# Forty products without a reader in the key half of an attention's ring

### Which function is being tuned?

```python
def _run_layer(x, c, pos, attend, w_ada, ...):
    ...
    h = _rmsnorm(x, g_norm_mix) * (1.0 + sc1) + sh1
    proj = h @ w_in
    qa, ka, va, fa, qb, kb, vb = jnp.split(proj, list(SPLITS), axis=-1)
    ...
    oa, ob, states = attend(qa, ka, va, lf, qb, kb, vb)
    merged = jnp.concatenate([_rmsnorm(oa...), _rmsnorm(ob...)], axis=-1) @ w_o
    x = x + gt1 * merged
    h2 = _rmsnorm(x, g_norm_ffn) * (1.0 + sc2) + sh2
    x = x + gt2 * _moe(h2, w_router, e_bias, w_gate, w_up, w_down, ws_gate, ws_up, ws_down)

def attend_prompt(qa, ka, va, lf, qb, kb, vb):
    oa = _fox_prompt(qa, ka, va, lf)
    ob = _dilated_prompt(qb, kb, vb)
    ...

def attend_sample(qa, ka, va, lf, qb, kb, vb, l=l):
    oa = _fox_decode(qa, ka, va, lf, cache_k_a[l], cache_v_a[l], cache_lf_a[l], page_table)
    ob, wk, wv = _dilated_decode(qb, kb, vb, cache_win_k[l], cache_win_v[l])
    ...
```

### What does the change do?

Ahead of each of the twenty key items, before its waits, TensorE does two products of 128x128 by 128x512. They read the identity matrix and a piece of the prompt's values, and write PSUM bank 7, which nothing reads before the first value item overwrites it.

```diff
+            def keep_busy():
+
+                for _ in range(2):
+                    mm(pb[7][:, :], lhsT=ident, rhs=v[:, 0, 0:W], start=True, stop=True)
+
             def score_item(i):
                 kind, g, n = ITEMS[i]
+                keep_busy()
                 for half in range(2):
                     pe.wait_ge(ring_in[i % RING][half], landed(i))
```

### What did one profiled run look like?

How to read it: one execution, slowest core, us unless ns; L and a number is a source line. 1 busy time by engine, 2 the same in 40 slices (tenths; PEclk the granted TensorE clock), 3 DMA queues, 4 the chain that set the end, 5 groups by cost and what they waited for, 6 DMA issues and landing times.

```text
span 1276.3 us, 20474 instructions
## 1 busy us (share of the span) xinstructions
PE 1111.2 (87%) x7112; PEld 546.7 (43%) x7112; DVE 562.8 (44%) x1614; ACT 238.2 (19%) x544; POOL 250.0 (20%) x296
## 2 busy tenths in 40 slices
PE   3999999977787888999989999888888988888992
PEld 1677875433453335455444343333333433333440
DVE  2356476134454342234754554334443434443435
ACT  3132343122334144012101010001000101000100
POOL 0200000042423230000012233222122222222221
PEclk9899999998899796999999999889999989998996
DMA  9979999999999899999599999999999999999965
GB/s 370 421 308 339 377 361 349 332 345 381 341 363 387 318 363 402 396 351 367 241 355 338 343 385 379 406 387 394 394 399 397 389 396 394 399 403 373 379 172 158
DMA packets 91673, 457.92 MB, mean 359 GB/s; under 512 B 14864, under 2 KB 15408, under 8 KB 66864
## 3 DMA queue, kind: packets, MB, share of 16 engines
q1 hardware_dynamic: 59728, 347.84, 69.2%
q0 software_dynamic: 27472, 81.48, 20.5%
q10 hardware_dynamic: 4368, 27.27, 5.8%
HBM read 432.02 MB, written 103.63 MB: 420 GB/s over the span
## 4 chain that ended last, share of the span: by engine, by line
PE 69%; DMA 12%; issue 6%; DVE 6%; SPq 5%; ACT 1%; POOLq 0%; DVEq 0%
PE banks L783 22%; PE banks L807 11%; PE banks L1817 8%; DMA reg_w<-in_w_down 6%; PE banks L615 4%; PE banks L1807 4%; PE banks L770 3%; SPq L1643 2%; PE banks L677 2%; DVE reg_s L2075 2%; DMA reg_w<-in_cache_k 2%; SPq L1644 2%; PE banks L1984 1%; PE banks L1942 1%; PE banks L704 1%
## 5 line engine op out<-in xcount | busy, mean ns | idle before, releaser
L783 PE MATMUL banks<-reg_q,reg_w 128*32 128x512 f32 (+2 forms) x896 | 211.7, 637 | 21.0 <-issue 18.5
L1204 DVE SCALAR_TENSOR_TENSOR reg_w<-banks,small,reg_w 128x256 f32<-128x256 f32 x44 | 21.3, 484 | 272.9 <-ACT reg_w L1413 272.9
L807 PE MATMUL banks<-reg_q,reg_w 128*32 128x512 f32 (+2 forms) x584 | 132.5, 620 | 6.8 <-issue 6.3
L1567 POOL DMA_INDIRECT routed_sum<-reg_w,sidx x76 | 108.3, 1425 | 138.3 <-DMA routed_sum<-reg_w,sidx 63.2
L783 PEld LDWEIGHTS banks<-reg_q,reg_w 128*32 128x32 f32 (+2 forms) x896 | 69.1, 134 | 125.7 <-issue 124.9
L1563 POOL DMA_INDIRECT reg_w<-h_rows,gidx x44 | 46.2, 1049 | 370.2 <-DVE gidx L1164 334.7
L1413 ACT ACTIVATE reg_w<-banks 128x256 f32<-128x256 f32 x44 | 16.9, 385 | 538.5 <-PE banks L783 538.5
L783 PE MATMUL banks<-spare,reg_w 128*32 128x512 f32 (+2 forms) x320 | 102.2, 605 | 3.6 <-issue 3.6
L783 PE MATMUL banks<-reg_s,reg_w 128*32 128x512 f32 (+1 forms) x384 | 89.3, 625 | 9.8 <-issue 9.0
L783 PE MATMUL banks<-hT,reg_w 128*32 128x512 f32 (+2 forms) x384 | 89.7, 617 | 6.8 <-issue 6.8
L1817 PE MATMUL banks<-hT,reg_q 128*128 128x260 f32 x384 | 89.6, 393 | 3.9 <-DVE spare L2041 2.3
(11 more groups left out here) (382 smaller groups left out, 1617.4 us busy)
## 6 DMA issues: line engine op xcount, KB each, us to landing
reg_q<-in_w_gate_up SPq DMA_DIRECT2D x33, 2048.0 KB, 34.4
reg_q<-in_w_down SPq DMA_DIRECT2D x33, 1024.0 KB, 33.2
out_win_k_s<-in_win_k SPq DMA_DIRECT2D x8, 3968.0 KB
out_win_v_s<-in_win_v ACTq DMA_DIRECT2D x6, 3968.0 KB
reg_w<-in_w_ada SPq DMA_DIRECT2D x11, 2048.0 KB, 11.8
hT<-in_w_gate_up SPq DMA_DIRECT2D x11, 2048.0 KB, 33.3
spare<-in_w_gate_up SPq DMA_DIRECT2D x10, 2048.0 KB, 37.1
reg_s<-in_w_gate_up SPq DMA_DIRECT2D x10, 2048.0 KB, 35.8
```

What stands on the lines that cost most here:

```text
L783: last = mm(pb[j % 2][of, :], lhsT=xT[:, j % 2, k, of], rhs=wgu[LOAD[p] % NBUF][:, k, :], start=(k == 0), stop=(k == KC - 1))
L807: last = mm(pb[6 + hh][of, :], lhsT=aT[:, j % 2, c, of], rhs=down_w(LOAD[p] % NBUF, c, hh), start=(c == 0), stop=(c == 1))
L1567: nc.gpsimd.indirect_dma_start(rsum[n], bass.IndirectOffsetOnAxis(ap=idx[0:of.stop - of.start, :], axis=0), y[of, u, :], None, bounds_chec ...
```

### How long did it take before?

| what | value |
|---|---|
| time, median of 3 runs | 1277.45 us (1274.41 to 1281.79) |
| time of the profiled execution | 1278.37 us |
| its span | 1276.3 us |
| TensorE matmul busy | 1111.2 us (87%), 7112 instructions |
| VectorE busy | 562.8 us (44%) |
| ScalarE busy | 238.2 us (19%) |
| GpSimd busy | 250.0 us (20%) |
| mean granted TensorE clock | 0.944 of full speed |
| DMA moved | 457.92 MB, mean 359 GB/s |

### Did it help?

The kernel needs nearly the same time, 0.43% more.

The kernel with the products takes 1284.80 us, the median of 19 runs (1277.47 to 1290.17), against 1279.35 us for the kernel before in the same series (1274.41 to 1284.24). The ratio is 1.0043 with a 95% interval of 1.0029 to 1.0057: 5.45 us or 0.43% slower. That is clear of the noise and about half a per cent, as the interval reaches to 0.57%.

What follows compares the result with a forecast made beforehand. Ring transfers were taken to set most of the pace. Eleven pairs cost 9.5 us, the clock returns about 5, later waits absorb most of some 4, leaving 1 us; likeliest no change, 1278.5 us, range 1270 to 1287 us.

Steps and rivals of the forecast that it cites:

- The transfers set the pace of the stage, and TensorE has slack: Between about 270 and 380 us, full DMA engines set most of the pace; TensorE is busy 15.59 and 17.20 of 20 us.
- A pair of products, as it stands ahead of each item, costs 0.86 us, twenty 17.2 us at the full clock: Ahead of the key items, products cost 0.43 us each; twenty pairs 17.2 us, or 34.4 us at half clock.
- Nine of twenty pairs fall into waits, and eleven push the rest back by 9.5 us: At the key items, six waits for the ring (15.1 us) and three for VectorE (5.1 us) hide pairs; eleven cost 9.5 us.
- The clock gives back about 5 us: In the key scoring, shorter gaps keep TensorE's clock at 1.00 instead of 0.84 to 0.90, saving about 5 us.
- Later waits for the ring take up most of what remains, and 1 us reaches the end: After the delayed items, later ring waits absorb most of some 4 us, since transfers stay queued; 1 us reaches the end.
- The strongest way to slower: the ring's buffers are released late, 1287 us: In the key scoring, the clock stays and eleven pairs delay slot release without stream backlog; all 9.5 us reach the end.

### Why the prediction held its range and missed its terms

The main cause: the change makes TensorE the limit of the attention's key half (from its first score to the first item of values), where the transfers of the ring had been. TensorE's work there is some 74 us at or near the full clock without the products (74.44 us with two per item, 74.24 us with four), and the stage took 113.25 us before. The 40 products add 40.81 us, which makes 115.25 us, more than the stage had; with 5.16 us of idle time left it took 120.41 us, and TensorE waited for no transfer in it. That is 7.16 us more in the profiled pair of executions and the place of the 5.45 us that the medians differ by. Three runs show it. With one product ahead of each item, 22.10 us of work, the kernel took 1279.27 us, against 1279.12 us for the kernel before: what stays under the transfers' time is free. With four, 1317.31 us: the stage grew by a further 31.62 us for 32.79 us of further work. With the pair moved behind the release of the buffer, 1285.95 us and the same 115.26 us of busy time: it is the sum of work that counts, and a release that is earlier by the item's own pair gives nothing back.

Point by point, the forecast being 1278.5 us, most likely within half a per cent, in a range of 1270 to 1287 us:

- *The transfers set the pace of the stage, and TensorE has slack.* This held for the kernel before: its DMA share was 0.99 over the stage, TensorE was idle for 27.98 us, and one product per item left the time alone. (Of the two transfers named for it, the one of 9.43 us that ends at 470.4 us lies in the value half, behind the stage that changed.) With the pair it was no longer so, and the prediction didn't ask at which amount of work the limit changes hands.
- *A pair of products, as it stands ahead of each item, costs 0.86 us, twenty 17.2 us at the full clock.* This is the step that failed. A pair took 1.91 us of the chain, and the twenty 40.81 us of busy time. The price was taken from a piece of the chain with 32 matmuls in 13.74 us, read as 32 products. A 32-bit product is two matmul instructions here: 40 products brought 80 records, 7192 against 7112. So that piece was 16 products at 0.86 us each, and a pair is 1.72 us by its price; the pairs in the chain took 1.72 to 1.91 us, and the first one 3.45 us.
- *Nine of twenty pairs fall into waits, and eleven push the rest back by 9.5 us.* The count of waits, at that price, was the wrong way to get at it. Once the pairs delay TensorE, transfers that had been waited for are already there at the next item: the waits for the ring went from 15.1 us in six places to none, and idle time in all gave 22.82 us, much more than the nine pairs of 0.86 us (7.7 us) that were counted as hidden.
- *The clock gives back about 5 us.* The direction was right and the size too small. The granted clock of the stage rose from 0.89 to 0.99, and TensorE's work without the products fell from 85.27 to 74.44 us, by 10.83 us. Not all of that is the clock. By lines, six groups of the same instructions fell by 8.25 us in all (the scores of the ring alone from 42.09 to 37.08 us). The other 2.58 us are overlap of the products with their neighbours, which the difference of busy times counts to the products: the busy times of the single lines add up to 4.6 us more than the stage's before, and to 7.1 us more after.
- *Later waits for the ring take up most of what remains, and 1 us reaches the end.* They took up nothing: the value half took 126.27 us before and 126.08 us after, so the whole 7.16 us went through it. The experts were 1.00 us shorter, which is little beside the 10 us over which the 19 runs of the kernel before spread.
- *The strongest way to slower: the ring's buffers are released late, 1287 us.* The time came close to it, but not by that way: the clock did rise, and with the release put ahead of the pair the kernel took 1285.95 us.

So the forecast of little change came out by luck, through errors that cancel: a pair was priced at less than half, while idle time gave back about three times what it was credited with (22.82 us against 7.7 us) and the clock 8.25 us against 5 us.

On the clock, these lines show what its gain is made of. In the timeline of the kernel before (start us, us, engine, line, operation), TensorE had sat idle for 5.69 us, and 32 matmuls then took 3.64 us, where the next item's same 32, after 0.64 us of idle time, took 1.93 us:

```profile
289.17 3.64 PE L1942 MATMUL banks<-reg_q,reg_w 128*32 128x256 f32 x32 [5.69 <-DMA reg_q<-in_cache_k]
...
295.53 1.93 PE L1942 MATMUL banks<-reg_q,reg_w 128*32 128x256 f32 x32 [0.64 <-DMA reg_q<-in_cache_k]
```

In the kernel after, the item at the same place has a pair ahead of it and no wait:

```profile
292.05 1.98 PE L1931 MATMUL banks<-reg_q,cst 128*128 128x512 f32 x4
293.96 1.93 PE L1948 MATMUL banks<-reg_q,reg_w 128*32 128x256 f32 x32
```

The granted clock is 0.50 over the 3.64 us and 1.00 over both of the 1.93 us: the slow item ran at the lower of the clock's two levels, 1.2 and 2.4 GHz, and the stage's 0.89 is a mean over both. The Trainium skill, in "TensorE: Matmul & The Clock Gate", section "What's actually happening", says that the throttled level is the default and that activity releases it. The traces agree: the stage's clock rose from 0.89 to 0.98 with 22.10 us of added work and to 1.00 with 73.60 us. But the gain was worth nothing where transfers set the time: with one product the clock was 0.98 and TensorE's work without the products 8.96 us shorter (85.27 to 76.31), and the kernel took the same time.

### What carries over to other kernels?

Ahead of adding work that raises TensorE's clock, set the stage's whole work at the full clock, the added work with it, against the time that the transfers need. Here 98.4 us of work in a stage of some 111 us was free, and 115.3 us was not. The faster clock bought nothing here either while transfers set the time, so that the added work at best broke even. Price a product by counting its instructions in the trace: an f32 product of 128x128 by 128x512 was two matmuls, 0.82 to 1.1 us of busy time, and not one.

### What was not expected of the hardware?

One product ahead of each item, 22.10 us in a stage of 111 us, already raised the granted clock from 0.89 to 0.98, and two or four products per item added only 0.01 or 0.02 to that. In the value half, where nothing was added, the clock stayed at 0.84 to 0.85 in all five kernels.
